# Two-layer hybrid decoder trunk: the output product is begun before its last two input tiles, the router product follows the normed tiles one by one, and the last expert's scattered sum is added from the bank into the result

### What is the reference?

```python
def block(x, c, pos, lw, ffn, ...):
    mod = jax.nn.silu(c) @ lw['w_ada'] + lw['b_ada']
    sh1, sc1, g1, sh2, sc2, g2 = jnp.split(mod[:, None, :], 6, axis=-1)
    h = rms_norm(x, lw['norm1_g']) * (1 + sc1) + sh1
    mix, ... = mix_layer(h, ...)   # cat([out_a, out_b, out_c, out_d]) @ w_out, 1024 x 1024
    x = x + g1 * mix
    h = rms_norm(x, lw['norm2_g']) * (1 + sc2) + sh2
    x = x + g2 * ffn(h)
    return x, (...)

def moe(h, router, w1, w3, w2):
    logits = (h @ router).astype(jnp.float32)
    vals, idx = lax.top_k(logits, TOP_K)          # 2 of 8
    gates = jax.nn.softmax(vals, axis=-1)
    y = jnp.zeros_like(h)
    for e in range(N_EXPERTS):
        g_e = jnp.sum(jnp.where(idx == e, gates, 0.0), axis=-1, keepdims=True).astype(h.dtype)
        y = y + g_e * swiglu(h, w1[e], w3[e], w2[e])   # 1024 -> 3584 -> 1024
    return y
```

### What does the change do?

TensorE waits for the first six `CAT` tiles (the reads and signals that finish them), makes six of the eight matmuls of output tiles 0 and 1, then waits for `cat` and finishes both; tiles 2 to 7 are made as before. The router product takes, for each normed tile as it is signalled, the matmuls of the two groups of 128 tokens, in two banks, and makes the group of 8 tokens after that. After the expert loop ScalarE issues a one-column Copy ahead of its wait for the last expert's sum; VectorE first adds `Y` times the gate to `X`, and then adds each scattered tile from its bank, times the gate, to `X`, without the addition to `Y`.

```diff
--- before.py
+++ after.py
@@ -1099,17 +1099,30 @@
                     one(l, f'rn{c}', heads, BCT[:, c, :])
 
                 pe.wait_ge(row_used, RPOS[ROWS_OF[l][-1]] + 1)
-                pe.wait_ge(ev["cat"], l + 1)
-                for m in range(KC):
-                    if m % 4 == 0:
-                        wait_unit(pe, ('out', l, m // 4))
+                who, count = read_no(l, 'o3')
+                pe.wait_ge(job_read[who], count)
+                pe.wait_ge(ev["gate_silu"], 3 * (l + 1))
+                pe.wait_ge(ev["gla_cat"], l + 1)
+
+                def project_out(m, first, last):
+
                     w = unit(('out', l, m // 4)).rearrange("p (c n) -> p c n", n=COLS)
-                    if m >= 2:
-                        pe.wait_ge(out_added, l * KC + m - 1)
-                    for c in range(KC):
+                    for c in range(first, last):
                         ins = mm(psum[m % 2][:, 0:T], w[:, c, (m % 4) * P:(m % 4 + 1) * P], CAT[:, c, :],
                                  start=(c == 0), stop=(c == KC - 1))
-                    ins.then_inc(out_done, 1)
+                    return ins
+
+                wait_unit(pe, ('out', l, 0))
+                for m in range(2):
+                    project_out(m, 0, KC - 2)
+                pe.wait_ge(ev["cat"], l + 1)
+                for m in range(2):
+                    project_out(m, KC - 2, KC).then_inc(out_done, 1)
+                for m in range(2, KC):
+                    if m == 4:
+                        wait_unit(pe, ('out', l, 1))
+                    pe.wait_ge(out_added, l * KC + m - 1)
+                    project_out(m, 0, KC).then_inc(out_done, 1)
                 norm_sum(l, 'rms2', Z[:, 0:KC, :], ev["squares2"])
                 if l % 2 == 0:
                     def dense_piece(q):
@@ -1150,14 +1163,16 @@
                 else:
 
                     rows = (P, P, NS)
-                    pe.wait_ge(ev["h2"], (l + 1) * KC)
-                    for tt, n in enumerate(rows):
-                        for c in range(KC):
-                            ins = mm(psum[0][0:n, tt * NE:(tt + 1) * NE], H[:, c, tt * P:tt * P + n], RW[:, c, :],
-                                     start=(c == 0), stop=(c == KC - 1))
+                    pe.wait_ge(out_added, l * KC + KC)
+                    for c in range(KC):
+                        pe.wait_ge(ev["h2"], l * KC + c + 1)
+                        for tt in range(2):
+                            mm(psum[tt][:, 0:NE], H[:, c, tt * P:(tt + 1) * P], RW[:, c, :],
+                               start=(c == 0), stop=(c == KC - 1))
+                    for c in range(KC):
+                        ins = mm(psum[0][0:NS, NE:2 * NE], H[:, c, NP:T], RW[:, c, :],
+                                 start=(c == 0), stop=(c == KC - 1))
                     ins.then_inc(router_done, 1)
-
-                    pe.wait_ge(out_added, l * KC + KC)
                     for i in range(6):
                         tt, half = i // 2, i % 2
                         n = rows[tt]
@@ -1622,6 +1637,7 @@
                         with act.If(p < passes):
                             with act.Fori(0, NE) as e:
                                 expert(p, e)
+                    chain(A(small(245), EPSB, ACT.Copy))
                     copy_sum(lambda per, n: passes * (NE * per) + n)
             for half in range(2):
                 c = slice(4 * half, 4 * half + 4)
@@ -2068,8 +2084,9 @@
                     d.add(V.memset(logits, 0.0))
                     d(V.memset(SLG[:, :, :, :], 0.0))
                     dve.wait_ge(router_done, 1)
-                    d.add(V.tensor_copy(logits[:, 0:2, :], psum[0][:, 0:2 * NE].rearrange("p (a e) -> p a e", a=2)))
-                    d(V.tensor_copy(logits[0:NS, 2, :], psum[0][0:NS, 2 * NE:3 * NE]))
+                    for tt in range(2):
+                        d.add(V.tensor_copy(logits[:, tt, :], psum[tt][:, 0:NE]))
+                    d(V.tensor_copy(logits[0:NS, 2, :], psum[0][0:NS, NE:2 * NE]))
                     for tt in range(3):
                         d.add(V.max(top[:, tt, :], logits[:, tt, :]))
                     d.wait()
@@ -2206,16 +2223,25 @@
                             dve.wait_ge(slots_moved, p + 1)
                             V.memset(small(241), 0.0)
 
-                    low_sum(lambda per, n: passes * (NE * per) + n)
                     G2S = MOD[:, l, 5 * KC:6 * KC, :]
+
+                    for m in range(KC):
+                        d.add(stt(X[:, m, 0:NP], Y[:, m, 0:NP], G2S[:, m, 0:1], X[:, m, 0:NP], ALU.mult, ALU.add))
+                    d(tt_(Y[:, :, NP:T], Y[:, :, NP:T], G2S[:, :, 1:], ALU.mult))
+                    d(tt_(X[:, :, NP:T], X[:, :, NP:T], Y[:, :, NP:T], ALU.add))
+                    at = lambda per, n: passes * (NE * per) + n
+                    low_sum(at)
                     for half in range(2):
                         c = slice(4 * half, 4 * half + 4)
                         for m in range(4 * half, 4 * half + 4):
-                            add_scattered(lambda per, n: passes * (NE * per) + n, (m,))
-                            dve.wait_ge(scattered, passes * (NE * KC) + KC + m + 1)
-                            d.add(stt(X[:, m, 0:NP], Y[:, m, 0:NP], G2S[:, m, 0:1], X[:, m, 0:NP], ALU.mult, ALU.add))
-                        d(tt_(Y[:, c, NP:T], Y[:, c, NP:T], G2S[:, c, 1:], ALU.mult))
+                            b = psum[6 + m % 2]
+                            dve.wait_ge(scatter_done, at(KC, m + 1))
+                            d.add(stt(X[:, m, 0:NP], b[:, 0:NP], G2S[:, m, 0:1], X[:, m, 0:NP], ALU.mult, ALU.add))
+                            tt_(Y[:, m, NP:T], b[:, NP:T], G2S[:, m, 1:], ALU.mult).then_inc(scattered, 1)
+                        dve.wait_ge(scattered, at(KC, KC + 4 * half + 4))
+                        d.wait()
                         tt_(X[:, c, NP:T], X[:, c, NP:T], Y[:, c, NP:T], ALU.add).then_inc(ev["x_final"], 1)
+
 
 
 # ---- launch: one core; arrays are laid out feature-major, nothing else is done to them ----
```

### What did one profiled run look like?

One profiled execution on the slowest core, in us unless ns is written; L12 is line 12 of the kernel. 1 busy time (PEld: TensorE's weight loads), 2 busy tenths in 40 slices (PEclk: granted clock), 3 DMA queues, 4 the chain that ended last, 5 costly groups with the idle time before them and its releaser, 6 DMA issues.

```text
span 1944.7 us, 27519 instructions
## 1 busy us (share of the span) xinstructions
PE 1814.1 (93%) x9770; PEld 1440.6 (74%) x9770; DVE 1470.0 (76%) x1742; ACT 1037.4 (53%) x1393; POOL 228.0 (12%) x191
## 2 busy tenths in 40 slices
PE   5899798899998997977999999999999999999998
PEld 2687354799986873556788888888888888888886
DVE  0599385355565993755898989989889898898997
ACT  1221334143322213321778778777777787787875
POOL 2027900000002279100000000000000000000000
PEclk6897797899999976977899999999999999999998
DMA  9574798355418747922699999999999999999993
GB/s 360 209 275 168 261 418 282 130 174 174 152 33 293 282 162 259 413 106 87 250 364 337 364 366 339 366 333 365 373 334 365 358 342 369 339 362 365 337 370 122
DMA packets 238518, 552.21 MB, mean 284 GB/s; under 512 B 14793, under 2 KB 43633, under 8 KB 234097
## 3 DMA queue, kind: packets, MB, share of 16 engines
q1 hardware_dynamic: 224736, 475.96, 68.1%
q0 software_dynamic: 5920, 70.23, 9.1%
q10 hardware_dynamic: 7792, 5.08, 0.8%
HBM read 546.16 MB, written 5.08 MB: 283 GB/s over the span
## 4 chain that ended last, share of the span: by engine, by line
PE 86%; DVE 6%; DMA 4%; issue 2%; ACT 2%; SPq 0%; DVEq 0%; ACTq 0%
PE bank L800 19%; PE bank L801 19%; PE bank L802 19%; PE bank L762 11%; PE bank L1110 3%; PE bank L767 3%; DMA ring_low<-w_ada 2%; PE bank L818 2%; DMA ring_high<-w_ada 1%; PE bank L841 1%; PE bank L929 1%; PE bank L927 1%; PE bank L739 1%; DVE ring_high L1885 1%; PE bank L746 1%
## 5 line engine op out<-in xcount | busy, mean ns | idle before, releaser
L1690 DVE TENSOR_TENSOR WL<-ring_low,WH 128x1024 fp32r<-128x1024 f32 (+1 forms) x705 | 853.7, 1269 | 132.4 <-ACT WH L1383 81.9
L1591 ACT ACTIVATE WH<-ring_low 128x1024 fp32r<-128x1024 f32 x672 | 676.2, 1062 | 80.1 <-PE bank L802 78.5
L800 PE MATMUL bank<-WH,HGH 128*128 128x512 f32 x896 | 354.4, 396 | 4.3 <-DVE WL L1690 4.3
L802 PE MATMUL bank<-WH,HGL 128*128 128x512 f32 x896 | 349.9, 391 | 0.0
L801 PE MATMUL bank<-WL,HGH 128*128 128x512 f32 x896 | 349.7, 390 | 0.0
L800 PEld LDWEIGHTS bank<-WH,HGH 128*128 128x128 f32 x896 | 168.8, 188 | 37.3 <-DVE WL L1690 4.6
L802 PEld LDWEIGHTS bank<-WH,HGL 128*128 128x128 f32 x896 | 168.7, 188 | 35.7
L801 PEld LDWEIGHTS bank<-WL,HGH 128*128 128x128 f32 x896 | 169.0, 189 | 32.8
L800 PE MATMUL bank<-WH,ATH 128*128 128x512 f32 x448 | 175.8, 393 | 0.0
L802 PE MATMUL bank<-WH,ATL 128*128 128x512 f32 x448 | 174.5, 390 | 0.0
L801 PE MATMUL bank<-WL,ATH 128*128 128x512 f32 x448 | 174.4, 389 | 0.0
(11 more groups left out here) (381 smaller groups left out, 2644.3 us busy)
## 6 DMA issues: line engine op xcount, KB each, us to landing
ring_low<-moe_w SPq DMA_DIRECT2D x336, 1024.0 KB, 7.3
ring_low<-ffn_w SPq DMA_DIRECT2D x33, 1024.0 KB, 5.3
ring_low<-w_ada SPq DMA_DIRECT2D x16, 2048.0 KB, 20.0
ring_high<-w_ada SPq DMA_DIRECT2D x8, 2048.0 KB, 20.4
ring_low<-w_in SPq DMA_DIRECT2D x7, 2048.0 KB, 17.5
ring_low<-w_out SPq DMA_DIRECT2D x4, 2048.0 KB, 14.6
ring_high<-w_in SPq DMA_DIRECT2D x3, 2048.0 KB, 12.1
C<-consts SPq DMA_DIRECT2D x1, 1170.0 KB, 20.0
```

The lines of the kernel that those rows point to most:

```text
L800: mm(out, sh, mh, start=start, stop=False)
L802: return mm(out, sl, mh, start=False, stop=stop)
L1591: A(WH2[:, n % (2 * NSPLIT), :], eraw[q % NRAW][:, n % 2 * HALF:(n % 2 + 1) * HALF], ACT.Copy).then_inc(high_ready, 1)
L1690: return tt_(out, full, high.bitcast(F32), ALU.subtract)
```

### How long did it take before?

| what | value |
|---|---|
| median of 3 runs | 1944.89 us (1934.96 to 1949.08) |
| the profiled execution | 1946.58 us, span 1944.7 us |
| mean granted TensorE clock | 0.933 of full speed |
| TensorE matmul busy | 1814.1 us (93%) |
| VectorE busy | 1470.0 us (76%) |
| ScalarE busy | 1037.4 us (53%) |
| chain that ended last | PE 86%, DVE 6%, DMA 4%, issue 2%, ACT 2% |
| the expert loop | from 933.51 to about 1930 us of the span |

### What did the forecast say?

TensorE was taken to set the time before and after all four places, so savings there carry to the end: 2.8 + 5.2 + 4 + 2.6 = 14.6 us of 1944.9, giving 1930.5 us, range 1920 to 1940.

### What happened to the run time?

Change in run time: -0.56%.

The changed kernel takes 1935.68 us (median of 20 runs, 1931.66 to 1942.87) against 1945.88 us before (20 runs beside them, 1934.96 to 1950.7): ratio 0.9944, 95% interval 0.9935 to 0.9953, which is 10.9 us (9.1 to 12.6) of 1945.88. It was forecast at 1930.5 us, 14.6 us faster.

A forecast was written before the change was run, and what follows sets the result against it.

The forecast's parts named there:

- Layer 0: Output product of layer 0: tile 2 begins near 342.3 instead of 345.1, after VectorE's three subtractions; about 2.8 us saved.
- Layer 1: Output product of layer 1: no subtractions in the way, tile 2 begins near 863.8 instead of 869.0; about 5.2 us saved.
- Router: Router product: two thirds hide behind VectorE's norm; 4.3 us less for the transposes, 3.5 for VectorE's part, taken as 4.
- End: After the expert loop: 0.9 us from the early table load, 0.2 us a tile from shorter steps; together 2.6 us.
- The rival of a slower kernel: Idle time between output tiles 1 and 2 lowers the clock for following stages: 1949 us; slower by over 1%: 0.03.

### Why the prediction had the side right and the size a third too large

**Main cause of the measured outcome.** TensorE used to stand while VectorE and ScalarE made the last two input tiles of the output product: 6.8 us in layer 0, 6.0 in layer 1. In layer 1 the early matmuls turn this wait into work, and the stage from the norm matmuls ahead of the product to the second norm behind it falls from 36.0 to 30.6 us: 5.4 of the 10.9 us gained. The router product, made tile by tile behind VectorE's norm, gives 3.75 us (its stage took 39.5 to 39.6 us in three traces with the new router, 43.0 and 43.3 in two with the old one), the end of the program 0.8, and layer 0, with the same edit as layer 1, only 1.2. The expert loop is unchanged (996.9 us from first to last expert matmul before, 997.2 after), so next to nothing is given back there. With the output product changed alone the kernel took 0.9958 (0.9941 to 0.9974) of the time before: that part reaches the end. Of the forecast's four terms, two came out near what was measured (layer 1, and the router by errors that cancel) and two were too large, layer 0 by 1.6 us and the end by 1.8 us; these two are nearly all of the difference.

**Layer 0: 2.8 us forecast, 1.2 found; this is the first step that failed.** The prediction saw that VectorE's three subtractions stand ahead of the first addition, and the start of tile 2 came out as it put it: 14.3 us after the norm matmuls, against 17.2 before, 2.9 us sooner. But it priced the six later tiles as before, though it named the fall of the clock as the strongest way to a slower kernel. TensorE waits 5.36 us for the bank and then has a granted clock of 0.58 for 3.5 us, so the six tiles take 23.05 us where 21.3 us were taken at 1.00 before. With the output product changed alone, and with the old end put back, the six tiles took 24.2 and 24.6 us and the stage 38.3 and 38.7 us (38.4 before), so layer 0 gained nothing in those traces. When VectorE made the first two additions before those subtractions, the wait was gone, the six tiles ran at a clock of 1.00, and the stage took 30.4 us. For this stage the cause is shown: it is the order of VectorE's queue. That the 6.8 us gained over the changed kernel reach the end is not shown: the whole kernel took 0.9911 (0.988 to 0.9942) of the time before, which overlaps with the changed kernel's 0.9935 to 0.9953. The Trainium skill, TensorE: Matmul & The Clock Gate, Part 1, says that an idle TensorE is put back to 1.2 GHz; the trace agrees, with 1.00 before the wait and 0.58 after it.

**Layer 1: 5.2 us forecast, 5.4 found.** The early part took the 6 us wait at a clock of 0.68, and as no subtractions stand in VectorE's queue there, tile 2 could start right behind tile 1. In four kernels with this edit the stage took 29.6 to 30.6 us.

**Router: 4 us forecast, 3.75 found, from two errors that cancel.** The two groups of 128 tokens were to keep pace with VectorE and leave 0.6 us; TensorE, at a clock of 0.50, needs 0.87 us per normed tile where VectorE makes one in 0.66, and 2.8 us were left over. The group of 8 tokens was priced like the others, at 2.5 us, and took 0.5.

**End: 2.6 us forecast, 0.8 found; this is the second step that failed.** The forecast had 0.9 us from the table load and the rest from shorter steps, 0.2 us in each of 8 tiles (which is 1.6, so its terms add up to 14.5 us and not 14.6, and 1944.9 less that is 1930.4). VectorE's new pass over `X` ahead of the sum did end after the sum arrived, but later than assumed: VectorE starts it after 1.62 us of idle time, and the low part of the last sum starts 0.57 us later than before, not 0.9 sooner. The steps from there on gave 2.06 us (9.11 to 7.05). VectorE alone does not set their pace: two tiles now take 1.46 us, and VectorE waits 0.2 to 0.4 us of it for TensorE, which makes the scattered sums in two banks at a granted clock of 0.59 and gets a bank back only after VectorE's second operation on it. So to VectorE's last instruction 1.5 us were gained, and the last store, which the forecast did not look at, took 0.7 of it back. With the old steps and the early Copy alone the same stretch took 9.96 us, against 11.23 before and 9.74 with the whole change: the 1.28 us table load is nearly all of it, and the reordered additions bring 0.2 us. To the end of the program they cost: 13.07 us with the old steps and the early Copy, 13.47 with the whole change (13.84 in the other kernel traced with the new steps), 14.27 before. The Trainium skill, ScalarE: Activation LUTs, section What ACT_TABLE_LOAD costs, gives about 1283 ns for the load and about 1380 ns for a drain beside it; the load agrees (1.28 us), and the 1.27 us gained by moving it leave no room for the drain here.

**The rival of a slower kernel** (1949 us, because the new wait between tiles 1 and 2 lets the clock fall) did not come, but its mechanism was there: against the 21.3 us of the kernel before, it cost the six later tiles of layer 0 between 1.7 and 3.3 us in the three traces with that wait, and stayed inside the product.

### What carries over to other kernels?

Starting a product on the inputs that are ready pays only if the engine that empties its banks is free at the new, earlier time: look up what stands in that engine's queue ahead of the first emptying, and move it behind. A wait that is merely shifted on TensorE can be paid a second time in the granted clock of the work behind it: here 5.4 us of waiting cost 1.7 to 3.3 us more. Before reworking the steps of an end, look for a table load in the stretch: here one early instruction of the next function took 1.28 us off the path, and the new work put in front of the last sum, with the later store, ate what the shorter steps gave.

### What did the runs show of the hardware that was not expected?

A matmul whose stationary side has 8 columns instead of 128 is much cheaper at the same moving size: 16 records in 0.56 us (35 ns each) against 32 records in 6.97 us (218 ns each), both one behind the other in the router product, in a stretch with a granted clock of 0.50.

The last store ended 3.04 to 3.11 us after VectorE's last instruction in the three kernels with the old steps, and 3.73 and 4.10 us after it in the two with the shorter ones, where the two halves of the result are stored about 2.9 us apart instead of 3.8. Why was not tried.

The norm matmuls of layer 0, ahead of every changed instruction, ended between 327.4 and 332.2 us in the five traces, and the unchanged stretch from layer 0's second norm to the end of layer 1's norm matmuls took between 482.9 and 491.7 us. This is why the parts are read from stages and not from the differences of single runs.
